# First projection normalised ahead in its second half; second projection's first loads and a stacked sample tile in the output projection

### What does this kernel compute?

```python
def rms_norm(x, w):
    y = x32 * lax.rsqrt(jnp.mean(x32 * x32, axis=-1, keepdims=True) + RMS_EPS)
    return y.astype(x.dtype) * w

def even_mixer(h, ...):                      # layer 0
    z = h @ w_in                             # 1024 -> 5120: q, k, v, g_a, u, g_b
    o_ret = retention(rotary(q), rotary(k) * RET_DK ** -0.5, v, s_ret)
    a_out = head_group_norm(o_ret, gn_w) * silu(g_a)
    y5 = gelu(s5_scan(u, ...))               # 64 groups, 64 complex states each
    y5 = y5 * sigmoid(y5 @ glu_w + glu_b)
    return concatenate([a_out, y5 * silu(g_b)]) @ w_out      # 2048 -> 1024

def odd_mixer(h, ...):                       # layer 1
    z = h @ w_in                             # 1024 -> 4096: q, f, i, g
    o = hgrn2_chunkwise(silu(q), log_f, 1 - f_gate, i, s_hg)
    return (head_rms_norm(o, norm_w) * silu(g)) @ w_out

for layer in range(2):
    x = x + mixer[layer](rms_norm(x, norm_w[layer]))
y = rms_norm(x, final_norm_w)
```

### Which lines change?

In `project_s5` the four first tiles of the second half are loaded during the first half's strips, squared by ScalarE after strips 21 and 23, and normalised in place by VectorE ahead of the first half's units; the other four are squared and normalised after the half's first transposes. For two of them VectorE makes the high part as well. Of the transposes, those of tiles 5 to 8 of the first half and 4 to 7 of the second are now made between the blocks of the half's first strip. In the output projection the sample tile comes 15th of 17; its low part stands in rows 32 to 39 of the stationary operand beside its high part in rows 0 to 7, and two matmuls take the place of three; VectorE then copies and adds the two row groups. During the last tile the first four normalised tiles and the first two weight strips of the second projection are loaded, into a place held free in all stages, and the wait for the last stores moves from the end of the stage to the loading engine's start of the next. There the zeroing of buffers comes ahead of the transposes, and the first eviction ahead of the constants of the gate.

```diff
         eps = sb("eps", [P, 1])
+        TURNS, AHEAD = ((5, 7, 9), (4, 8)), 4
         out_buf = [sb(f"out{i}", [P, L8, UCH]) for i in range(2)]
         out_flat = [o[:].rearrange("p l c -> p (l c)") for o in out_buf]
...
         h_last = sb("h_last", [P, 2, NPAIR])
+        sq, stat_b = sb("sq", [P, D]), sb("stat_b", [P, AHEAD, 3])
 
         held[0] = 0
...
                    turn_im[:].rearrange("p j c -> p (j c)")[:, 0:D]]
+        own_slots = [xt[0][:], xt[1][:], xn[0][:], xn[1][:]]
         (sq_done, rms_done, rstd_done, eps_set, xn_done, tp_done, hi_done, lo_done, w_hi_done, w_lo_done, blk_done,
          ev_done, zeroed, waited) = (sem(n) for n in (
...
             return hf * (NTH + 1) + t
 
         def slot_of(no):
-            return no % 4 if no <= NTH else (no - NTH - 1) % 2
+            return no % 4 if no <= NTH else (no - NTH - 1) % AHEAD
 
         def loads_of(no):
 
             return sum(slot_of(m) == slot_of(no) for m in range(no + 1))
+
+        def bank_pair(hf, t):
+            return t % 2
+
+        def x_of(hf, t):
+            return (own_slots if hf else x_slots)[slot_of(no_of(hf, t))]
+
+        def stat_of(hf, t):
+            return stat_b[:, t % AHEAD, :] if hf else stat[t % 2][:]
+
...
@@ -294,10 +311,11 @@
         def _(sp):
             def load_x(hf, t, tile, n):
                 no = no_of(hf, t)
-                last = max([m for m in range(no) if slot_of(m) == slot_of(no)], default=None)
-                if last is not None:
-                    sp.wait_ge(xn_done, last + 1)
-                sp.dma_start(x_slots[slot_of(no)][0:n, :], x_in["x"][tile, :, :] if n == P else x_in["s"])\
+                if hf and t >= AHEAD:
+                    sp.wait_ge(tp_done, no_of(hf, t - AHEAD) + 1)
+                elif hf == 0 and t >= 4:
+                    sp.wait_ge(xn_done, no - 3)
+                sp.dma_start(x_of(hf, t)[0:n, :], x_in["x"][tile, :, :] if n == P else x_in["s"])\
                     .then_inc(x_ld[slot_of(no)], 16)
...
                 strips(0, s0, n, job)
+                if s0 == SETUP_0:
+                    sp.wait_ge(setup_done, 2)
+                    for t in tiles_of(1)[:AHEAD]:
+                        load_x(1, *t)
+            for t in tiles_of(1)[AHEAD:]:
+                load_x(1, *t)
             sp.wait_ge(hs_done, NU + 1)
             sp.dma_start(out_s, s_new[:]).then_inc(out_st, 16)
-            for t in tiles_of(1):
-                load_x(1, *t)
             for s0, n, job in STRETCHES[1]:
                 if job == "unit":
...
                 if hf:
-                    act.wait_ge(blk_done, blocks_before(0, N_P0 - 1) + min((t * P + n - 1 + SHIFT) // 344 + 1, 3))
-                act.activation(h_hi[hf][:, :, t * P:t * P + n], tp_view(par, n), ACT.Copy).then_inc(hi_done, 1)
-
-            def prelude(hf):
-                tiles = tiles_of(hf)
-                square(hf, *tiles[0])
+                    act.wait_ge(blk_done, columns_free(t, n))
+                act.activation(h_hi[hf][:, :, t * P:t * P + n], tp_view(bank_pair(hf, t), n), ACT.Copy).then_inc(hi_done, 1)
+
+            def prelude():
+                tiles = tiles_of(0)
+                square(0, *tiles[0])
                 for front, back in zip(tiles[1:], tiles):
-                    square(hf, *front)
-                    high(hf, *back)
-                high(hf, *tiles[-1])
+                    square(0, *front)
+                    high(0, *back)
+                high(0, *tiles[-1])
+
+            def second_half():
+                tiles = tiles_of(1)
+                for t in tiles[2:AHEAD]:
+                    high(1, *t)
+                for t in tiles[AHEAD:]:
+                    square(1, *t)
+                for t in tiles[AHEAD:]:
+                    high(1, *t)
 
             def evict(hf, s0, i, par):
...
                 strips(0, s0, n, job)
-            prelude(1)
+                for t in {SETUP_0 + 2: (0, 1), SETUP_0 + 16: (2, 3)}.get(s0, ()):
+                    square(1, *tiles_of(1)[t])
+            second_half()
             for s0, n, job in STRETCHES[1]:
                 strips(1, s0, n, job)
 
...
         def _(dve):
             def normalise(hf, t, tile, n):
-                no, par = no_of(hf, t), no_of(hf, t) % 2
+                no, st = no_of(hf, t), stat_of(hf, t)
+                x = x_of(hf, t)[0:n, :]
+                to = x if hf else xn[t % 2][0:n, :]
                 dve.wait_ge(rms_done, no + 1)
-                dve.reciprocal(stat[par][0:n, 2:3], stat[par][0:n, 1:2]).then_inc(rstd_done, 1)
+                dve.reciprocal(st[0:n, 2:3], st[0:n, 1:2]).then_inc(rstd_done, 1)
                 dve.wait_ge(rstd_done, no + 1)
-                dve.scalar_tensor_tensor(out=xn[par][0:n, :], in0=x_slots[slot_of(no)][0:n, :],
-                                         scalar=stat[par][0:n, 2:3], in1=wrow[0:n, :],
...
             def low(hf, t, tile, n):
-                no, par = no_of(hf, t), no_of(hf, t) % 2
-                dve.wait_ge(hi_done, no + 1)
+                no, par = no_of(hf, t), bank_pair(hf, t)
                 cols = slice(t * P, t * P + n)
+                if hf and t < 2:
+                    dve.wait_ge(tp_done, no + 1)
+                    dve.wait_ge(blk_done, columns_free(t, n))
+                    dve.tensor_copy(h_hi[hf][:, :, cols], tp_view(par, n)).then_inc(own_hi, 1)
+                    dve.wait_ge(own_hi, t + 1)
+                else:
+                    dve.wait_ge(hi_done, no + 1 - 2 * hf)
                 dve.tensor_tensor(h_lo[hf][:, :, cols], tp_view(par, n), h_hi[hf][:, :, cols].bitcast(F32),
                                   ALU.subtract).then_inc(lo_done, 1)
 
-            def prelude(hf):
-                tiles = tiles_of(hf)
...
+                tiles = tiles_of(0)
+                normalise(0, *tiles[0])
                 for front, back in zip(tiles[1:], tiles):
-                    normalise(hf, *front)
-                    low(hf, *back)
-                low(hf, *tiles[-1])
+                    normalise(0, *front)
+                    low(0, *back)
+                low(0, *tiles[-1])
+
+            def second_half():
+                tiles = tiles_of(1)
+                for t in tiles[:AHEAD]:
+                    low(1, *t)
+                for t in tiles[AHEAD:]:
+                    normalise(1, *t)
+                for t in tiles[AHEAD:]:
+                    low(1, *t)
 
...
             dve.sem_inc(step_done, 1)
             dve.sem_inc(hs_done, 1)
+            for t in tiles_of(1)[:AHEAD]:
+                normalise(1, *t)
             units(0)
-            prelude(1)
+            second_half()
             units(1)
 
...
 
-            def prelude(hf):
-                if hf:
-                    pe.wait_ge(y_done, NU + 1)
-                for t, _, n in tiles_of(hf):
-                    no, par = no_of(hf, t), no_of(hf, t) % 2
+            def prelude(hf, first, last):
+                for t, _, n in tiles_of(hf)[first:last]:
+                    no = no_of(hf, t)
                     pe.wait_ge(xn_done, no + 1)
-                    if no >= 2:
+                    if hf and t == 1:
+                        pe.wait_ge(y_done, NU + 1)
+                    if t >= 2:
                         pe.wait_ge(lo_done, no - 1)
+                    x = own_slots[t % AHEAD] if hf else xn[t % 2]
                     for k in range(KD):
-                        ins = pe.transpose(tp_view(par, n)[:, k, :], xn[par][0:n, k * P:(k + 1) * P], ident[0:n, 0:n])
+                        ins = pe.transpose(tp_view(bank_pair(hf, t), n)[:, k, :], x[0:n, k * P:(k + 1) * P],
+                                           ident[0:n, 0:n])
                     ins.then_inc(tp_done, 1)
 
             def strip(hf, s0, i, par):
                 pe.wait_ge(w_lo_done, i * 2 + (N_P0 * hf + s0 + par + 1))
                 for b, (c0, n) in enumerate(HBLOCKS[hf]):
                     if s0 == 0 and par == 0:
+                        if b:
+                            prelude(hf, TURNS[hf][b - 1], TURNS[hf][b])
                         pe.wait_ge(lo_done, min(no_of(hf, (c0 + n + P - 1) // P), no_of(hf, len(tiles_of(hf)))))
...
@@ -914,19 +968,19 @@
                                 ins.then_inc(k_mm, 1)
                 rounds(pe, n // 2, two)
 
-            prelude(0)
+            prelude(0, 0, TURNS[0][0])
             for s0, n, job in STRETCHES[0]:
                 if job == "unit":
                     pe.wait_ge(wt_done, NPAIR + 2)
                     pe.wait_ge(k_done, NPAIR + 2)
                 strips(0, s0, n, job)
-            prelude(1)
+            prelude(1, 0, TURNS[1][0])
             for s0, n, job in STRETCHES[1]:
                 strips(1, s0, n, job)
 
 
 def retention_combine(nc, a, z, y_dram, mix, out_p, out_s, w_out, x_in, x_out, norm_w, sem, z_stored,
-                      glu):
+                      glu, after):
 
 
...
@@ -1076,10 +1134,12 @@
             return row_parts(staged[:, r % 4, :], hf)
 
```

(158 more changed lines are left out.)

17 lines of the change are left out of this document (9 added, 8 removed).

### Where does the old version spend its time?

One profiled execution on the slowest core, in us unless ns is written; L12 is line 12 of the kernel. 1 busy time (PEld: TensorE's weight loads), 2 busy tenths in 40 slices (PEclk: granted clock), 3 DMA queues, 4 the chain that ended last, 5 costly groups with the idle time before them and its releaser, 6 DMA issues. The chain is left out here.

```text
span 3194.6 us, 45924 instructions
## 1 busy us (share of the span) xinstructions
PE 3054.3 (96%) x16972; PEld 2697.6 (84%) x16972; DVE 1528.4 (48%) x2906; ACT 1029.1 (32%) x1738; POOL 1085.4 (34%) x676
## 2 busy tenths in 40 slices
PE   6999899799999989899999989999999999999999
PEld 6999899688888889786788859999988888888786
DVE  7999345403454178876322222133345444446543
ACT  4111122321221145553211110034544443456651
POOL 2222222132223266461122102344534443445441
PEclk8999999899999999999999989999999998999889
DMA  5433655356554265655432332353343343344333
GB/s 140 107 121 121 195 156 176 122 99 172 168 168 161 77 226 196 218 183 199 185 131 104 113 109 80 93 159 97 123 126 123 107 138 106 116 133 135 122 120 119
DMA packets 377214, 442.89 MB, mean 139 GB/s; under 512 B 46264, under 2 KB 315192, under 8 KB 367856
## 3 DMA queue, kind: packets, MB, share of 16 engines
q1 hardware_dynamic: 278672, 373.05, 36.8%
q10 hardware_dynamic: 98400, 67.91, 6.9%
HBM read 285.26 MB, written 159.81 MB: 139 GB/s over the span
## 5 line engine op out<-in xcount | busy, mean ns | idle before, releaser
L860 PE MATMUL p_psum<-p_h_hi,p_w_hi 128*128 128x344 f32 (+1 forms) x1600 | 563.9, 352 | 0.0
L860 PE MATMUL p_psum<-p_h_lo,p_w_hi 128*128 128x344 f32 (+1 forms) x1600 | 557.9, 349 | 0.0
L860 PE MATMUL p_psum<-p_h_hi,p_w_lo 128*128 128x344 f32 (+1 forms) x1600 | 557.5, 348 | 0.0
L2664 PE MATMUL p_psum<-p_h_hi,p_w_hi 128*128 128x344 f32 (+1 forms) x1248 | 449.8, 360 | 8.5 <-DVE p_h_lo L2383 3.4
L2664 PE MATMUL p_psum<-p_h_lo,p_w_hi 128*128 128x344 f32 (+1 forms) x1248 | 443.4, 355 | 0.0
L2664 PE MATMUL p_psum<-p_h_hi,p_w_lo 128*128 128x344 f32 (+1 forms) x1248 | 441.9, 354 | 0.0
L423 POOL CAST p_w_hi<-p_w_raw 128x1024 fp32r<-128x1024 f32 x80 | 90.3, 1128 | 799.4 <-PE p_psum L860 640.1
L860 PEld LDWEIGHTS p_psum<-p_h_hi,p_w_hi 128*128 128x128 f32 x1600 | 302.3, 189 | 34.0 <-issue 9.5
L860 PEld LDWEIGHTS p_psum<-p_h_hi,p_w_lo 128*128 128x128 f32 x1600 | 302.3, 189 | 25.4
L860 PEld LDWEIGHTS p_psum<-p_h_lo,p_w_hi 128*128 128x128 f32 x1600 | 302.3, 189 | 24.5
L2401 DVE COPY p_out<-p_psum 128x344 f32<-128x344 f32 (+1 forms) x156 | 90.7, 583 | 464.9 <-PE p_psum L2664 464.8
(11 more groups left out here) (356 smaller groups left out, 6064.1 us busy)
## 6 DMA issues: line engine op xcount, KB each, us to landing
p_w_raw<-in_w_in SPq DMA_DIRECT2D x144, 512.0 KB, 5.1
z<-p_out ACTq DMA_DIRECT2D x64, 512.0 KB, 3.5
z<-p_out SPq DMA_DIRECT2D x64, 512.0 KB, 3.2
p_raw<-z SPq DMA_DIRECT2D x32, 1024.0 KB, 5.5
rg_raw<-z SPq DMA_DIRECT2D x16, 1536.0 KB
c_m_raw<-m SPq DMA_DIRECT2D x16, 1024.0 KB, 6.9
u_s<-p_out SPq DMA_DIRECT2D x128, 73.0 KB, 3.0
p_shared<-u_s SPq DMA_DIRECT2D x32, 292.0 KB, 5.3
```

The source lines that it names most:

```text
L860: ins = pe.matmul(bank, wv[par][:, k, :], h[hf][:, k, c0:c0 + n], start=(k == 0 and j == 0), stop=(k == KD - 1 and j == 2))
L2664: ins = pe.matmul(bank, wv[par][:, k, :], h[hf][:, k, c0:c0 + n], start=(k == 0 and j == 0), stop=(k == KD - 1 and j == 2))
```

### How long did it take before?

| what | us |
|---|---|
| median of 3 runs (lowest, highest) | 3187.33 (3180.42, 3204.66) |
| the profiled execution's own time, and its span | 3196.37, 3194.6 |
| TensorE busy in matmuls, share of the span | 3054.3, 96% |
| VectorE, ScalarE, GpSimd busy | 1528.4, 1029.1, 1085.4 |
| transposes of the first projection (L848): idle before them | 43.5, of it 35.0 until VectorE's normalising |
| first transposes of the second projection (L2642): idle before them | 12.5, until a load of a normalised tile |
| first strips of layer 1 (L2664): longest idle until an eviction by VectorE (L2401) | 2.6 |
| mean granted clock of TensorE: whole span; 10.3 to 40.1 us; 583 to 630 us; 1880 to 1896 us | 0.96; 0.66; 0.69; 0.73 |
| one tile's copy of transposes by ScalarE (L2260), subtraction by VectorE (L2383) | 1.0, 1.2 |
| first DMA issue of the last stage (the identity, L2048), last DMA issue of the stage before (L1421) | 1891.02, 1887.66 |

### Faster or slower?

Change in run time: -0.46%.

The changed kernel took 3174.04 us (median of 7 runs, 3171.01 to 3179.46), against 3187.33 us before (median of 7 runs too). The medians are 13.3 us apart. The ratio of runs side by side is 0.9954, with a 95% interval of 0.9935 to 0.9972: faster by 14.7 us of 3187, between 9 and 21. The forecast was 3156, in a range of 3143 to 3170.

What follows compares the result with a forecast made beforehand. TensorE is busy 96% of the span, so only its idle or halved-clock stretches can be won. The terms 14 + 4 + 7 + 7 = 32 us off 3187 gave about 3156 us, range 3143 to 3170.

Steps and rivals of the forecast that it cites:

- second half of the first projection: Between the first half's last unit and the second half's first strip: four tiles normalised ahead start transposes at once, 14 us won.
- the sample's tile: In the output projection: 64 of the sample output tile's 96 matmuls, 0.227 us apart, remain; 7 us won.
- the joint: Output to second projection: stores' landing and tile loads leave the path, 4 us; earlier eviction and tile loads, 3 us more.
- the interleaved transposes of the first half: First projection's start: block 0 moves ahead of tiles 5 to 8, whose normalising waits hand part back; 4 us won.
- The way in which the forecast thought that it might turn slow: First half's units: early normalisations wait on VectorE for ScalarE's squares, hold units back, stall TensorE; 3200 us, slower 0.02.

### Why was the prediction wrong?

It forecast 3156 us, a gain of 32 us (from 3187 that makes 3155), from four parts; measured were 3174.04 us, a gain of 14.7 us. Three parts held within 2 us in the traces and made the gain: 13.5 us in the second half of the first projection, 5.2 us by the sample's tile, 7.3 us at the joint. The fourth turned round: the first half lost 5.9 us. Below, a strip is one of the 40 pieces of 128 output channels that TensorE makes in each half of the first projection.

**The main cause of the miss: the interleaved transposes of the first half.** The forecast started the first strip as soon as five of nine tiles stood ready, 10 us earlier, and let the rest of the transposes run between its blocks. It counted some 4 us of that as won. It saw that the normalising of the later tiles would wait, but it did not follow VectorE beyond it to its next task. TensorE did start the strip at 29.2 us instead of 40.1. But VectorE has to subtract each transposed tile before it begins its own set-up of the S5 recurrence, and that set-up, with VectorE busy for 46.2 of the 47 us from 70 to 117 us, ends last: TensorE already waited 4.3 us for its tables at strip 7 in the kernel before. That row was in the list of waits, and the forecast passed it over. With the transposes of the last four tiles behind blocks of matmuls, VectorE began the set-up at 46.0 instead of 42.1 us, TensorE waited 11.0 us in all, and the first half ended 5.9 us later instead of 4 us earlier. With all nine tiles put first again, and the rest of the change kept, that wait was 4.8 us, the first half ended 5.2 us sooner, and the kernel took 3170.96 us, 0.9938 of the kernel before, against 0.9954 (the intervals overlap). Put into the kernel before alone, the interleaving brought no gain (1.0003, at most 3.5 us within the interval) and strip 12 came 4.9 us later. With all tiles first and VectorE's set-up delayed by 3.9 us, strip 7 came 4.5 us later. A set-up 22.8 us late moved the end of the half by 20.5 us and the kernel by 18.5 us, there mostly through a wait of 14.8 us for ScalarE's evictions, which stood behind the same set-up.

The advice of the Trainium skill ("Perfetto Trace Analysis", Optimization Strategy) is to find the gaps on the engine that limits, and the semaphore and the instruction that end each of them. Here the gap of 4.3 us at strip 7, ended by a VectorE copy, was the one to follow; the trace agrees, as that wait is the one that grew to 11.0 us.

**A smaller part: the early loads.** The second half's first four tiles, 512 KB each, were now loaded during the first half, at 156 to 158 us, and the forecast put the cost of that at nothing. They stretched strip 9 from 13.2 to 15.1 us, while VectorE waited for its stores of tables, and put strip 12 back by 1.3 us where all nine tiles stood first. Issued at 335 us instead, they left that strip at 13.2 us, but the eight copies behind them took 16.4 us to issue instead of 13.1, and the load of the recurrence's first inputs comes after these copies; the wait for it grew from 8.7 to 12.7 us, and the kernel was not faster (0.9948).

**Second half of the first projection, forecast 14 us: 13.5 us in the trace.** The first strip began 10.5 us behind the last unit matmul of the first half, where 9.5 had been worked out, and the second strip 32.7 us behind it instead of 46.2. Of this some 3 us can be chance: with the first projection left as it was, another trace took 43.4 us. Normalising ahead did what it was taken to do. The way in which the forecast thought that it might turn slow, VectorE held back ahead of the units, was not seen: TensorE's wait at the first unit was 8.7 us, and 10.0 before.

**The sample's tile, forecast 7 us: 5.2 us in the trace of the changed kernel,** and 6.8 us where the joint and the sample tile alone were changed. 32 matmuls at 0.227 us are 7.3 us. In the trace of the changed kernel eight of the first twelve matmuls of this stage came 0.38 to 0.43 us apart, at the lower clock, which gave back 1.6 us.

**The joint, forecast 4 + 3 us: 3.7 + 3.6 us.** The first transpose came 9.2 us after the start of the last output matmul instead of 12.9, and the way from there to the second strip was 30.6 us instead of 34.2, as the first eviction no longer waited for the constants. Joint and sample alone gave a ratio of 0.9964, or 11.5 us, beside 14.5 us in the trace.

**What stays open.** With the first half right (a loss of 5.9 for a gain of 4) the forecast would have been 22 us, or 3165. The traces account for 20 us, the ratio for 14.7 with an interval of 9 to 21. The profiled execution of the kernel before was 9 us above the median of its runs, which is enough for the other 5 us; but whether they are chance or a small loss in stages that the change doesn't edit wasn't settled. Those stages differed by 13 us between eight kernels (2171.8 to 2184.8 us). The shortest had the clock at its lower level for 150 us in them, the longest for 170.

### What carries over to other kernels?

Before work is moved to fill an engine's idle time, follow what the other engines do next: here five tiles' head start for TensorE put VectorE's next task 4 us back, and that task was the one that ended last, 80 us later. A wait of a few us in the list, far behind the edited lines, can mark a chain without slack, as the 4.3 us did here. The parts at the joint between two stages, where all engines stand together, gave in the trace about what had been forecast: 3.7 and 3.6 us for 4 and 3.

### What did the runs show of the hardware that was not expected?

**VectorE slowed beside GpSimd.** In the set-up an operation of two SBUF inputs on 128x1024 elements took 1.22 us, but 2.06 or 3.31 us when it ran against GpSimd. Timeline of the kernel before, VectorE:

```profile
97.70 1.22 DVE L672 TENSOR_TENSOR p_turn_re<-p_xt 128x1024 f32<-128x1024 f32 x1
98.84 2.06 DVE L673 TENSOR_TENSOR p_turn_im<-p_xn 128x1024 f32<-128x1024 f32 x1
100.94 3.31 DVE L668 TENSOR_TENSOR p_xt<-p_turn_re 128x1024 f32<-128x1024 f32 x1
```

and GpSimd:

```profile
98.76 1.07 POOL L423 CAST p_w_hi<-p_w_raw 128x1024 fp32r<-128x1024 f32 x1 [6.84 <-PE p_psum L860]
99.91 3.25 POOL L425 TENSOR_TENSOR p_w_lo<-p_w_raw,p_w_hi 128x1024 fp32r<-128x1024 f32 x1
```

GpSimd has such a pair for each weight strip, so the splitting of this one took 2.9 us (2.06 + 3.31 - 2 x 1.22) from a VectorE chain that has no slack. The Trainium skill ("SBUF — State Buffer", Who interferes with whom) says that a VectorE instruction with two SBUF inputs contends with a GpSimd instruction that reads SBUF, and calls the shared port pair an exclusive lock. The rows agree with that: the VectorE instruction that started 0.08 us behind GpSimd's cast of 1.07 us took 0.84 us longer. No run here moved the splitting elsewhere.

**The same work at another clock.** With nothing changed in it, one stretch of the last stage took 26.8 us in one trace and 21.8 in the other, with a mean granted clock of 0.81 and 0.92. Windows of the same 122 matmuls of TensorE, before and changed:

```profile
2979.95:3006.75 26.80, 24.59 (x122) 21.49 (x121) 14.87 (x33) 20.69 (x47) 10.70 (x9) 0.81 0.33 109
```

```profile
2954.00:2975.80 21.80, 21.32 (x122) 18.46 (x121) 10.72 (x22) 16.14 (x31) 10.70 (x9) 0.92 0.40 134
```

This difference did not last: by the end of the kernels it had been given back elsewhere. Over the whole kernel the lower level (1.2 of 2.4 GHz) held for 208 to 263 us in eight kernels that hardly differ in their matmuls. The Trainium skill ("TensorE: Matmul & The Clock Gate", What's actually happening) says that the same kernel shows another number of slow matmuls from run to run. These traces, of near-equal kernels and one each, agree in kind. For a change worth 0.5% it means that a pair of traces must be compared stage by stage, at the stages that were edited.
